# 128 stationary columns for the experts' matmuls, and a rescheduled mixing stage, in a decoder layer

**Profiler page.** One profiled execution on the slowest core, in us unless ns is written; L12 is line 12 of the kernel. 1 busy time (PEld: TensorE's weight loads), 2 busy tenths in 40 slices (PEclk: granted clock), 3 DMA queues, 4 the chain that ended last, 5 costly groups with the idle time before them and its releaser, 6 DMA issues.

```text
span 1759.8 us, 22599 instructions
## 1 busy us (share of the span) xinstructions
PE 1719.5 (98%) x7871; PEld 1274.9 (72%) x7871; DVE 1530.6 (87%) x1274; ACT 1060.8 (60%) x814; POOL 181.3 (10%) x180
## 2 busy tenths in 40 slices
PE   7999989999999999999999999999999999999977
PEld 6888878878886777777777777777777777777646
DVE  4999988957577999999999999999999999999875
ACT  5222222245266777777777777777777777777544
POOL 1000000000001111211121112111211111111100
PEclk9999999999999999999999999999999999999979
DMA  5333322223387999999999999999999999999461
GB/s 179 96 96 96 96 84 61 77 67 97 132 326 298 362 371 367 373 368 375 364 368 373 371 363 377 371 368 363 372 375 366 359 375 368 365 371 372 181 244 48
DMA packets 110614, 485.39 MB, mean 276 GB/s; under 512 B 11443, under 2 KB 20619, under 8 KB 77232
## 3 DMA queue, kind: packets, MB, share of 16 engines
q1 hardware_dynamic: 102240, 464.88, 71.0%
q0 software_dynamic: 8208, 19.99, 3.6%
q10 hardware_dynamic: 128, 0.03, 0.0%
HBM read 476.71 MB, written 16.78 MB: 280 GB/s over the span
## 4 chain that ended last, share of the span: by engine, by line
PE 95%; DVE 2%; DMA 1%; ACT 1%; issue 0%; ACTq 0%; DVEq 0%; SPq 0%
PE banks L839 35%; PE banks L555 22%; PE banks L861 20%; PE banks L844 5%; PE banks L943 2%; PE banks L831 2%; PE banks L762 1%; PE banks L822 1%; PE banks L813 1%; DVE cv L1450 1%; PE banks L918 1%; PE banks L773 1%; PE banks L679 0%; DMA b_raw<-in_b_gu 0%; PE banks L638 0%
## 5 line engine op out<-in xcount | busy, mean ns | idle before, releaser
L1757 DVE TENSOR_TENSOR lo<-wslot,hi 128x2048 fp32r<-128x2048 f32 x253 | 567.7, 2282 | 28.1 <-ACT hi L1155 28.1
L1155 ACT CAST hi<-wslot 128x2048 fp32r<-128x2048 f32 x252 | 482.1, 1913 | 163.6 <-PE banks L839 111.7
L1762 DVE TENSOR_TENSOR lo<-wslot,hi 128x2048 fp32r<-128x2048 f32 x128 | 292.9, 2289 | 47.1 <-ACT hi L1164 47.1
L1164 ACT CAST hi<-wslot 128x2048 fp32r<-128x2048 f32 x128 | 244.8, 1915 | 110.4 <-PE banks L839 79.6
L839 PE MATMUL banks<-hi,xT_lo 128*96 128x512 f32 x896 | 243.1, 393 | 0.0
L839 PE MATMUL banks<-hi,xT_hi 128*96 128x512 f32 x896 | 243.0, 393 | 0.0
L839 PE MATMUL banks<-lo,xT_hi 128*96 128x512 f32 x896 | 242.9, 392 | 0.0
L989 ACT CAST whi<-raw 128x1024 fp32r<-128x1024 f32 x80 | 83.9, 1053 | 260.4 <-DMA raw<-in_w_in 200.0
L839 PEld LDWEIGHTS banks<-lo,xT_hi 128*96 128x96 f32 x896 | 144.6, 161 | 62.2
L839 PEld LDWEIGHTS banks<-hi,xT_lo 128*96 128x96 f32 x896 | 144.6, 161 | 62.1
L839 PEld LDWEIGHTS banks<-hi,xT_hi 128*96 128x96 f32 x896 | 144.3, 161 | 62.4 <-DVE lo L1757 0.4
(11 more groups left out here) (266 smaller groups left out, 2368.3 us busy)
## 6 DMA issues: line engine op xcount, KB each, us to landing
wslot<-in_w_gu SPq DMA_DIRECT2D x256, 1024.0 KB, 7.0
wslot<-in_w_down SPq DMA_DIRECT2D x128, 1024.0 KB, 7.8
raw<-in_w_in SPq DMA_DIRECT2D x40, 512.0 KB, 3.7
raw<-in_w_in SPq DMA_DIRECT2D x32, 256.0 KB, 3.1
yb<-y_rows SPq DMA_DIRECT2D x4, 2048.0 KB, 10.4
raw<-in_w_ret_out SPq DMA_DIRECT2D x8, 512.0 KB, 3.8
raw<-in_w_conv_out SPq DMA_DIRECT2D x8, 512.0 KB, 3.7
raw<-in_w_o SPq DMA_DIRECT2D x8, 512.0 KB, 3.8
```

What stands on the lines that cost most here:

```text
L1155: nc.scalar.copy(hi[s % 4][:], wslot[s][:]).then_inc(gu_hi, 1)
L1164: nc.scalar.copy(hi[r][:], wslot[GU_SLOTS + r][:]).then_inc(dn_hi, 1)
L1757: V.tensor_tensor(lo[s][:], wslot[s][:], hi[s % 4][:].bitcast(F32), ALU.subtract).then_inc(gu_lo, 1)
L1762: V.tensor_tensor(lo[GU_SLOTS + r][:], wslot[GU_SLOTS + r][:], hi[r][:].bitcast(F32), ALU.subtract).then_inc(dn_lo, 1)
```

**Old kernel.**

| what | value |
|---|---|
| time, median of three runs | 1760.48 us |
| time of the profiled execution; its span | 1761.58 us; 1759.8 us |
| busy: TensorE, VectorE, ScalarE | 1719.5, 1530.6, 1060.8 us (98%, 87%, 60%) |
| weight loads of TensorE | 1274.9 us |
| chain of waits: share of TensorE | 95% (gate and up 35% and 5%, down 20%, chunks 22%) |
| longest waits of TensorE | 8.6 us for the first inputs; 5.6 us ahead of the last stage; 5.3 us ahead of the first turning of q and k, for VectorE's product into `g` |
| one tap on VectorE (240 of them, 163.1 us) | 0.68 us |
| moved in memory | 485.39 MB, 276 GB/s over the span |

**Computes.**

```python
u = rms_norm(x, g_mix) @ w_in                        # 1024 x 7168
q, k, v, g_ret, glu_a, glu_b, m_ret, m_conv = split(u)
ret = head_group_norm(retention_chunkwise(rotary(q), rotary(k) * DK**-0.5, v))
y_ret = (silu(g_ret) * ret) @ w_ret_out
c = causal_depthwise_conv(glu_a * sigmoid(glu_b), w_dw, b_dw)    # 31 taps
y_conv = silu(layer_norm(c)) @ w_conv_out + b_conv_out
x = x + (sigmoid(m_ret) * y_ret + sigmoid(m_conv) * y_conv) @ w_o
# 32 experts, the rows of a token's four experts:
gu = xe @ w_gu[e] + b_gu[e]                          # 1024 x 2048
gate, up = min(gu[:, :FF], 7), clip(gu[:, FF:], -7, 7)
y = ((up + 1) * gate * sigmoid(1.702 * gate)) @ w_down[e] + b_down[e]
x = x + sum over the four experts of weight * y
x = x + sigmoid(rms_norm(x, g_ple) @ w_ple_gate) * (p @ w_ple_proj)
out = rms_norm(x, g_final)
```

**Modification.** In the experts the stationary operand of the bias, gate, up and down matmuls is now 128 columns wide instead of 96: it reads on into the 32 columns behind, which are those of the next block of 128 input channels, and the results in the 32 extra PSUM rows are not used. The last block has nothing behind it and stays at 96 columns; it is no longer the last in order. The selector of the bias is extended by the 32 columns of `sel_col`. The three terms of one bank now stand in a row, where the kernel before went over the four (two) banks for each term. In the mixing stage six taps move from slice (10, 2) to (11, 1), (11, 2) and (12, 0), the first turning of q and k waits for two emptied banks instead of four (VectorE waits for all four), and the second copy of k on ScalarE moves from slice (11, 2) to (11, 3).

```diff
+ROW_TILE = (0, 1, 2, 3, 4, 5, 7, 6)
...
-              (10, 0): 8, (10, 1): 8, (10, 2): 8, (10, 3): 2, (11, 0): 8, (11, 1): 1, (11, 2): 6, (11, 3): 8,
-              (12, 0): 1, (12, 1): 6, (12, 2): 8, (12, 3): 1, (13, 0): 8, (13, 1): 8, (13, 2): 6}
+              (10, 0): 8, (10, 1): 8, (10, 2): 2, (10, 3): 2, (11, 0): 8, (11, 1): 3, (11, 2): 8, (11, 3): 8,
+              (12, 0): 3, (12, 1): 6, (12, 2): 8, (12, 3): 1, (13, 0): 8, (13, 1): 8, (13, 2): 6}
...
-        sel = at("sel", 18.25, [P, CAP], F32R)
-        sel_col = at("sel_col", 18.625, [P, NE])
+        sel_wide = at("sel_wide", 18.25, [P, P], F32R)
+        sel, sel_col = sel_wide[:, 0:CAP], sel_wide[:, CAP:P]
...
+        def stationary(a, kt):
+            wide = P if kt < CT - 1 else CAP
+            return a[:].rearrange("p k c -> p (k c)")[:, kt * CAP:kt * CAP + wide], wide
...
-        K_TURNED = {(10, 3): 0, (11, 2): 1, (12, 1): 2, (13, 0): 3}
+        K_TURNED = {(10, 3): 0, (11, 3): 1, (12, 1): 2, (13, 0): 3}
...
-                    src = gu_w[bass.ds(e, 1), s].rearrange("o p n -> (o p) n")
+                    src = gu_w[bass.ds(e, 1), ROW_TILE[s]].rearrange("o p n -> (o p) n")
...
-                    wait_evacuated(pe, CH_MC - 1, 4)
+                    wait_evacuated(pe, CH_MC - 1, 2)
...
-                    nc.tensor.matmul(bank[b][0:CAP, :], sel[:], b_gu[:, b * NCOL:(b + 1) * NCOL],
+                    nc.tensor.matmul(bank[b][:], sel_wide[:], b_gu[:, b * NCOL:(b + 1) * NCOL],
                                      start=True, stop=False)
...
-                    if s < GU_SLOTS - 1:
-                        for a, w in terms:
-                            for b in range(4):
-                                mm = nc.tensor.matmul(bank[b][0:CAP, :], a[:, s, :], w[:, b * NCOL:(b + 1) * NCOL],
-                                                      start=False, stop=False)
-                    else:
...
+                    for b in range(4):
+                        for i, (a, w) in enumerate(terms):
+                            cols, wide = stationary(a, ROW_TILE[s])
+                            mm = nc.tensor.matmul(bank[b][0:wide, :], cols, w[:, b * NCOL:(b + 1) * NCOL],
+                                                  start=False, stop=(s == GU_SLOTS - 1 and i == 2))
...
-                    for kk in range(2):
+                    for kk in (0, 1) if r < 3 else (1, 0):
                         kt = 2 * r + kk
-                        for i, (a, w) in enumerate(((actT_hi, hi[r]), (actT_hi, lo[GU_SLOTS + r]), (actT_lo, hi[r]))):
-                            for n2 in range(2):
-                                mm = nc.tensor.matmul(bank[4 + n2][0:CAP, :], a[:, kt, :],
+                        for n2 in range(2):
+                            for i, (a, w) in enumerate(((actT_hi, hi[r]), (actT_hi, lo[GU_SLOTS + r]),
+                                                        (actT_lo, hi[r]))):
+                                cols, wide = stationary(a, kt)
+                                mm = nc.tensor.matmul(bank[4 + n2][0:wide, :], cols,
...
             def turned_qk(j):
                 dve.wait_ge(qkT_done, j + 1)
+                if j == 0:
+                    wait_evacuated(dve, CH_MC - 1, 4)
```

More of the change, by code:

```diff
@@ L835, in gate_up @@
                     terms = ((xT_hi, hi[s % 4]), (xT_hi, lo[s]), (xT_lo, hi[s % 4]))
-                    if s < GU_SLOTS - 1:
-                        for a, w in terms:
-                            for b in range(4):
-                                mm = nc.tensor.matmul(bank[b][0:CAP, :], a[:, s, :], w[:, b * NCOL:(b + 1) * NCOL],
-                                                      start=False, stop=False)
-                    else:
[L842 to L847, removed]
+                    for b in range(4):
[3 more added lines that the diff above has]
+                                                  start=False, stop=(s == GU_SLOTS - 1 and i == 2))
+                        if s == GU_SLOTS - 1 and b == 1:
+                            mm.then_inc(gate_done, 1)
                     mm.then_inc(gu_used, 1)
@@ L856, in down @@
                     pe.wait_ge(dn_lo, 4 * n + r + 1)
-                    for kk in range(2):
+                    for kk in (0, 1) if r < 3 else (1, 0):
                         kt = 2 * r + kk
-                        for i, (a, w) in enumerate(((actT_hi, hi[r]), (actT_hi, lo[GU_SLOTS + r]), (actT_lo, hi[r]))):
-                            for n2 in range(2):
-                                mm = nc.tensor.matmul(bank[4 + n2][0:CAP, :], a[:, kt, :],
+                        for n2 in range(2):
[3 more added lines that the diff above has]
+                                mm = nc.tensor.matmul(bank[4 + n2][0:wide, :], cols,
                                                       w[:, kk * D + n2 * NCOL:kk * D + (n2 + 1) * NCOL],
-                                                      start=(kt == 0 and i == 0), stop=(kt == CT - 1 and i == 2))
+                                                      start=(kt == 0 and i == 0), stop=(kt == CT - 2 and i == 2))
                     mm.then_inc(dn_used, 1)
@@ L1330, in _ @@
             pool.wait_ge(sel_col_ready, 1)
-            nc.gpsimd.tensor_copy(sel[:], sel_col[:, 0:1].to_broadcast([P, CAP])).then_inc(sel_ready, 1)
+            nc.gpsimd.tensor_copy(sel, sel_col[:, 0:1].bitcast(F32).to_broadcast([P, CAP])).then_inc(sel_ready, 1)
             for i in range(2):
@@ L1351, in select @@
             def select(e):
-                nc.gpsimd.tensor_copy(sel[:], sel_col[:, bass.ds(e, 1)].to_broadcast([P, CAP])).then_inc(sel_ready, 1)
+                nc.gpsimd.tensor_copy(sel, sel_col.bitcast(F32)[:, bass.ds(e, 1)].to_broadcast([P, CAP])).then_inc(sel_ready, 1)
             def scatter(n, e):
@@ L1704, in _ @@
             take_counts(3)
-            V.tensor_tensor(sel_col[:], ident[:, 0:NE], ident[:, NE:2 * NE], ALU.add).then_inc(sel_col_ready, 1)
+            V.tensor_tensor(sel_col, ident[:, 0:NE], ident[:, NE:2 * NE], ALU.add).then_inc(sel_col_ready, 1)
             dve.wait_ge(count_done, 1)
```

**After the run.** Change in run time: -0.24%.

The kernel after takes 1757.07 us (median of 11 runs, 1755.96 to 1758.9), the kernel before 1761.49 us beside it: a ratio of 0.9976, 95% interval 0.9968 to 0.9984. The change saves 4.4 us where 22 were forecast. The profiled execution has a span of 1756.3 us, 3.5 less than before.

What follows compares the result with a forecast made beforehand. The prediction took TensorE to bound the expert stage, with DMA close behind. It summed 16 us from the experts and 6 us from the mixing stage to 22 us saved: 1738 us, range 1726 to 1750 us.

Steps and rivals of the forecast that it cites:

- TensorE bounds the expert stage: Expert stage: TensorE is busy in all of its 920 us, with DMA share 0.98 and VectorE's 863 us behind it.
- the order alone, the terms of a bank in a row, brings nothing: Experts: at 96 columns six matmuls in a row take 0.230 us each against 0.231, so reordering should gain nothing.
- 128 columns take 0.225 us a matmul: Mixing stage's chunks: 178 matmuls in 40 us, so 6 ns less for each of an expert's 130 widened matmuls.
- the chunks' rate carries over to the experts: Experts: widened to 128 columns in their new order, matmuls should reach 0.225 us, at the same granted clock.
- the 16 us of the sum: Expert stage: the gain expected, most of the 22 us in all that the transfers allow.
- the transfers allow at most 0.7 us an expert: Expert stage: at a DMA share of 1.0 the 35.5 us an expert become 34.8 us, 22 us in all.
- the mixing stage gains 6 us: Mixing stage: moved taps and two banks less remove the 5.3 us wait before turning q and k; clock partly recovers.
- TensorE would wait for loads and its clock fall: Experts: each load wait drops the clock to 0.83, 3.4 us lost, 54 us over half the experts; slower, chance 0.04.
- The price named for it, 1784 us: Whole kernel: the time forecast if TensorE's load waits and clock falls cost 54 us in half of the experts.
- the full 25 us of the matmuls: Experts: 0.8 us an expert from the widened matmuls over 32 experts, before the transfers' limit.

**Why the prediction was right or wrong.**

The direction was right and the size was not: 4.4 us were saved of 22 forecast, and the measured 1757.07 us lies above the forecast range of 1726 to 1750 us. The direction is owed to the mixing stage alone, where the whole saving comes from; the experts, which should have given 16 us, got slower.

The main cause is the place of the stationary blocks, the 128 columns (96 before) that TensorE holds for one weight tile. Widened to 128 columns at a stride of 96, every other block starts 128 bytes off, and the twelve matmuls of its weight tile take 2.80 us against 2.77 before, while the others take 2.75 to 2.76. The period of an expert rose from 35.50 to 35.59 us. With the blocks put at a stride of 512 instead of 384 bytes (the tiles moved to make room, zeros behind each block), twelve matmuls took 2.72 us, the period fell to 35.13 us and the kernel took 1743.78 us. With nothing further changed but the place of those blocks, 128 bytes on, it was 2.79 us, 35.72 us and 1761.45 us.

The even blocks of the kernel after don't reach 2.72 us, since their first matmuls, just behind a slow block, are still slow: of the block that starts at 883.79 us the first six take 1.39 us, and later ones come 0.227 us apart (four in 0.91 us, 885.41 to 886.32).

- That TensorE bounds the expert stage: right. It is busy in all of the 920 us from 680 to 1600 us in every run, and the time followed its rate.
- That the order alone, the terms of a bank in a row, brings nothing: not contradicted. No run had the order alone; the kernel before had it in the last weight tile of an expert, whose twelve matmuls took 2.78 us (827.80 to 830.58), where the other tiles took 2.77. At 96 columns, in that order throughout and with the blocks at 512 bytes, twelve took 2.76 us, so order and place together bring 0.12 us an expert at that width.
- That 128 columns take 0.225 us a matmul: this step was mis-sized. The figure came from a count of 178 matmuls in 40 us of the mixing stage's chunks (its matmuls over 512 weight columns). But a matmul is shown for 0.39 us and starts 0.227 us after the one before it, so a window also counts those that reach over its edges. The timeline of the kernel before, in the chunks, has the true rate:

```profile
200.20 0.39 PE L555 MATMUL banks<-whi,h_lo 128*128 128x512 f32 x1
...
202.92 0.39 PE L555 MATMUL banks<-whi,h_lo 128*128 128x512 f32 x1
```

  Twelve in 2.72 us are 0.2267 us each. From 0.231 us that leaves some 4 ns for each of the 130 matmuls of an expert that became wide, 0.5 us an expert or 17 us in all, instead of 25. With the blocks at 512 bytes 0.37 us of it was measured in the period.
- That the chunks' rate carries over to the experts because the width, the order and the granted clock are the same: this is the step that failed, and with it the 16 us of the sum. The chunks' operand lies in blocks of 512 bytes, the experts' in blocks of 384. With the whole change the experts cost about 2 us (1757.07 us, against 1754.82 us with the new mixing stage alone). With the blocks at 512 bytes their matmuls reach the chunks' 2.72 us and they give 11.0 us (1743.78 us); with these shifted by 128 bytes they don't.
- That the transfers allow at most 0.7 us an expert, because a share of 0.98 can only go to 1.0: not reached, and so not tested. The shortest period was 35.13 us, and the bound was 34.8 us. But the share says little about how near the limit is: 373 GB/s moved at a share of 0.98 with 35.13 us an expert, 369 GB/s at 0.98 with 35.50 us, and 371 GB/s at 0.97 with 35.38 us.
- That the mixing stage gains 6 us: right. With that part alone the kernel took 1754.82 us, 7.2 less than before beside it. The wait of 5.3 us ahead of the first turning of q and k is gone, and the granted clock in the 20 us around it went from 0.83 to 1.00. The taps found room later on. Which of the moved taps and the two banks less did it was not separated. Of this gain the whole change keeps 3.5 us in the profiled executions: 2.55 us are lost to the experts' longer period and 1.4 us behind the last expert's start.
- That TensorE would wait for loads and its clock fall, the way to a slower kernel: it did not come. The granted clock is 1.00 from 680 to 1600 us in all the runs. The price named for it, 1784 us, counts the full 25 us of the matmuls; with the 16 us of the sum it would be 1792 us.

What the 1.4 us at the end consist of was not tested. From the last expert's start to the end of the span the kernel before took 135.8 us and the kernel after 137.3 us. The kernel with the mixing stage alone, whose experts are as before, took the most, 137.8 us, and the one with 96 columns at 512 bytes the least, 135.6 us. So it need not come from the experts' matmuls; executions of the kernel after alone spread from 1755.96 to 1758.9 us. The list of TensorE's waits in the kernel after (us in total, times, longest) has two candidates there:

```profile
PE banks L929 <- DVE x L1875: 2.6, 1, 2.6
...
PE banks L863 <- DVE lo L1766: 1.0, 1, 1.0
```

The first was 1.8 us before, and the second was not there.

**What to carry to other kernels.**

Take a rate from start to start in a timeline, not from a count in a window, when the gain sought is a few nanoseconds an instruction. Before carrying a rate from one stage to another, compare where the operands lie as well as their shapes: a slice widened into its neighbour keeps the old stride, and with it the old places. When the experts took the same time to 0.01 us in two kernels (1103.30 us, before and with the mixing stage alone), it was worth looking at the instructions and their operands before looking at the traffic.

**What the runs showed of the hardware that was not expected.**

The place of the stationary operand in a partition changes the rate of float32r matmuls with 512 moving columns, at the same width, data and granted clock: 0.2267 us each in blocks at 512 bytes, and 2.79 / 12 = 0.2325 us with these shifted by 128 bytes. The Trainium skill, in "SBUF — State Buffer", section "Operand start alignment", asks that an operand start at a multiple of its element size and calls that a matter of legality, not speed. Both places here are multiples of 4 bytes, and both are legal as it says; the speed differs by 2.6%.

What about the place counts is not settled, and it isn't the place alone. In the run with the blocks shifted by 128 bytes, the one block that stays at 96 columns also starts 128 bytes off. The first and the seventh of its matmuls, and the first of the next block, in two successive experts:

```profile
891.34 0.39 PE L851 MATMUL banks<-hi,xT_hi 128*96 128x512 f32 x1
...
892.70 0.39 PE L851 MATMUL banks<-hi,xT_hi 128*96 128x512 f32 x1
...
894.07 0.40 PE L851 MATMUL banks<-hi,xT_hi 128*128 128x512 f32 x1
...
927.03 0.40 PE L851 MATMUL banks<-hi,xT_hi 128*96 128x512 f32 x1
...
928.42 0.39 PE L851 MATMUL banks<-hi,xT_hi 128*96 128x512 f32 x1
...
929.80 0.39 PE L851 MATMUL banks<-hi,xT_hi 128*128 128x512 f32 x1
```

In the first expert it is fast, six in 1.36 us or 0.227 us each and twelve in 2.73 us. In the next the same instructions at the same place take 1.39 and 2.77 us, and so it goes on in turn over the experts. In the kernel after, the last block starts 128 bytes off too, and it isn't fast in any expert. Its first matmul, and the first of the next block:

```profile
889.34 0.40 PE L844 MATMUL banks<-hi,xT_hi 128*96 128x512 f32 x1
...
892.12 0.39 PE L844 MATMUL banks<-hi,xT_hi 128*128 128x512 f32 x1
```

Twelve take 2.78 us there. So neither where a block starts nor where it ends explains it alone. The loop over the experts runs the same instructions on operands at the same places each time, so something besides the places has a part in it; what that is was not tested.

A weight load of 128 columns is longer than one of 96. The groups of the kernel before (columns: busy us, mean ns of one, idle before), first the chunks' between 255 and 300 us:

```profile
L555 PEld LDWEIGHTS banks<-h_lo,whi 128*128 128x128 f32 x47 | 8.8, 188 | 1.7
```

and from its page, the experts':

```profile
L839 PEld LDWEIGHTS banks<-lo,xT_hi 128*96 128x96 f32 x896 | 144.6, 161 | 62.2
```

That is 188 ns against 161. The wide matmuls came closer together all the same, so the time shown for a load doesn't set the rate. It doesn't show the place either: with the blocks at 512 bytes and with these shifted, the experts' loads of 128 columns for gate and up are both shown at 188 ns. The Trainium skill, in "TensorE: Matmul & The Clock Gate", section "LDWEIGHTS (loading the stationary operand)", gives a load as the number of columns divided by 1.2, in ns; an estimate from it for 32 more columns is 32 / 1.2 = 26.7 ns. The 27 ns that they add here agree with that, and the two totals lie above it.

The four bias matmuls behind the transposes got slower with the width: from the first of them to the first matmul of gate and up it is 1.02 us in the kernel after (871.67 to 872.69) and 0.98 us at 96 columns with the blocks at 512 bytes (869.35 to 870.33).
